# Five small constants, moved eight pieces later in the queue of loads

**Trace summary.** How to read it: one execution, slowest core, us unless ns; L and a number is a source line. 1 busy time by engine, 2 the same in 40 slices (tenths; PEclk the granted TensorE clock), 3 DMA queues, 4 the chain that set the end, 5 groups by cost and what they waited for, 6 DMA issues and landing times.

```text
span 179.0 us, 2310 instructions; the slowest of 8 cores (174.0 to 179.0 us)
## 1 busy us (share of the span) xinstructions
PE 155.9 (87%) x818; PEld 125.9 (70%) x818; DVE 129.2 (72%) x203; ACT 105.0 (59%) x186; POOL 23.1 (13%) x37
## 2 busy tenths in 40 slices
PE   6959999999996899979996945799999999979960
PEld 6846888888774688556952515689888998868850
DVE  0347758583997978899797969999779269876261
ACT  5337697666977745753546390887575156765131
POOL 1000010350460000003300001505100000004010
PEclk9999999999999999999999997899999999999998
DMA  5899999989799571950003981217957714990003
GB/s 119 160 284 356 335 338 326 215 219 319 252 272 353 176 258 49 230 232 4 0 0 116 255 331 29 90 25 220 245 219 194 222 57 124 247 333 3 0 0 117
DMA packets 10810, 32.77 MB, mean 183 GB/s; under 512 B 1712, under 2 KB 2480, under 8 KB 10800
## 3 DMA queue, kind: packets, MB, share of 16 engines
q1 hardware_dynamic: 10512, 32.44, 59.3%
q10 hardware_dynamic: 288, 0.20, 0.3%
HBM read 32.11 MB, written 0.52 MB: 182 GB/s over the span
## 4 chain that ended last, share of the span: by engine, by line
PE 29%; DVE 18%; DMA 18%; SPq 14%; ACT 11%; issue 7%; POOL 1%; POOLq 0%; DVEq 0%; ACTq 0%
DMA raw<-in_pieces 18%; PE ps L800 12%; SPq L587 5%; SPq L615 4%; PE ps L860 4%; ACT prob L974 3%; PE ps L648 3%; SPq L606 3%; DVE ring_a L1082 3%; ACT ring_a L877 3%; PE ps L817 2%; PE ps L757 2%; PE ps L711 2%; DVE ps L1164 1%; SPq L602 1%
## 5 line engine op out<-in xcount | busy, mean ns | idle before, releaser
L655 PE MATMUL ps<-wkb,x_pairs 128*128 128x512 f32 x192 | 46.9, 399 | 2.3 <-DVE x_pairs L1067 2.3
L655 PEld LDWEIGHTS ps<-wkb,x_pairs 128*128 128x128 f32 x192 | 36.0, 191 | 10.5 <-DVE x_pairs L1067 3.2
L1082 DVE TENSOR_TENSOR ring_a<-raw,ring_a 128x1024 fp32r<-128x1024 f32 x19 | 23.6, 1258 | 6.8 <-ACT ring_a L877 6.8
L877 ACT ACTIVATE ring_a<-raw 128x1024 fp32r<-128x1024 f32 x19 | 19.7, 1054 | 6.3 <-DMA raw<-in_pieces 5.5
L800 PE MATMUL ps<-at_near,ring_a 128*128 128x512 f32 x60 | 15.0, 399 | 0.0
L648 PE MATMUL ps<-ring_a,x_pairs 128*128 128x512 f32 x60 | 15.0, 401 | 0.0
L974 ACT ACTIVATE prob<-ps,low 128x1024 f32<-128x1024 f32 x8 | 8.9, 1114 | 9.8 <-DVE low L1164 9.8
L648 PEld LDWEIGHTS ps<-ring_a,x_pairs 128*128 128x128 f32 x60 | 11.0, 188 | 3.1 <-DVE ring_a L1082 0.8
L800 PEld LDWEIGHTS ps<-at_near,ring_a 128*128 128x128 f32 x60 | 10.9, 188 | 2.4
L877 ACT ACTIVATE ahT<-ps 128x512 fp32r<-128x512 f32 x8 | 4.7, 589 | 9.6 <-PE ps L800 9.6
L800 PE MATMUL ps<-at_near,ring_b 128*128 128x512 f32 x36 | 9.0, 400 | 1.3 <-DVE at_far L576 1.3
(11 more groups left out here) (152 smaller groups left out, 302.7 us busy)
## 6 DMA issues: line engine op xcount, KB each, us to landing
raw<-in_pieces SPq DMA_DIRECT2D x39, 512.0 KB, 6.1
raw_early<-in_pieces SPq DMA_DIRECT2D x8, 512.0 KB, 11.3
raw_whole<-in_pieces SPq DMA_DIRECT2D x4, 512.0 KB, 7.8
raw<-in_pieces SPq DMA_DIRECT2D x7, 256.0 KB, 8.4
rope_raw<-in_pieces SPq DMA_DIRECT2D x1, 512.0 KB, 13.2
rope_cos<-in_pieces SPq DMA_DIRECT2D x1, 512.0 KB, 14.1
rope_sin<-in_pieces SPq DMA_DIRECT2D x1, 512.0 KB, 15.4
x_mine<-in_x_own SPq DMA_DIRECT2D x1, 512.0 KB, 7.2
```

Of the source, the lines that this page charges most:

```text
L655: mm = pe.matmul(ps[:, KEY_BANK[t], :], x_pairs[:, t % 4, a, k, t // 4 * P:(t // 4 + 1) * P], wkb[:, b, k, :], start=(k == 0 and n == 0), ...
L877: return nc.scalar.activation(out_, in_, ACT.Copy, scale=scale)
L1082: ins = nc.vector.tensor_tensor(lo, src, hi.bitcast(F32), ALU.subtract)
```

**Old kernel.**

| what | value |
|---|---|
| measured, two runs | 180.74 and 190.78 us |
| the profiled execution | 180.82 us, its span 179.0 us (core 7, the slowest; the others 174.0 to 178.0) |
| busy share of the span | TensorE 87%, VectorE 72%, ScalarE 59%, GpSimd 13% |
| the constants' issues on SyncE | from 19.37 to 26.70 us |
| `wmask`, the last of them | issued at 26.19 us, landed 13.4 us later |
| DMA, GB/s from 28 to 31 and 31 to 33 us | 339, 325 |
| DMA, GB/s from 33, 35, 37 and 39 us on (2 us each) | 180, 150, 234, 246 |
| granted TensorE clock from 28 to 61 us | 1.00 of full speed |

**Reference program.**

```python
h = rmsnorm(x, norm_w[l], NORM_EPS)
proj = jnp.einsum('bsd,de->bse', h, w_in[l])          # 1024 x 1024 by 1024 x 3328
q_a, k_a, v_a, g_a, q_b, k_b, v_b, g_b = jnp.split(proj, SPLITS, axis=-1)
...  # rotary positions on q_a, k_a, q_b, k_b
out_a = sliding_window_sink_attention(q_a, k_a, v_a, sinks[l]) * jax.nn.silu(g_a)
lam = (jnp.exp(jnp.sum(lambda_q1[l] * lambda_k1[l]))
       - jnp.exp(jnp.sum(lambda_q2[l] * lambda_k2[l])) + lambda_init)
out_b = differential_attention(q_b, k_b, v_b, lam, subln_w[l], lambda_init) * jax.nn.silu(g_b)
#   in it: softmax(masked scores 0) - lam * softmax(masked scores 1), times v_b,
#   then rmsnorm with subln_w, times (1 - lambda_init)
x = x + jnp.einsum('bse,ed->bsd', jnp.concatenate([out_a, out_b], -1), w_o[l])
return rmsnorm(x, final_norm_w, NORM_EPS)
```

**Modification.** The loads of pieces 17 to 24 are issued ahead of the five constants rather than behind them. Nothing else is different.

```diff
             for dst, src in ((cos[:], cos_t), (sin[:], sin_t)):
                 sp.dma_start(dst, src).then_inc(table_in, 16)
-            for n in range(BEHIND - 1, BEHIND + 2):
+            for n in range(BEHIND - 1, BEHIND + 10):
                 load(n)
             for dst, src in ((lam_in, lam_t.broadcast_to([P, 4, HD])), (sink[:], sinks), (sub_w[:], subln_w.broadcast_to([P, P])),
                              (mask[:], mask_t), (wmask[:], wmask_t.broadcast_to([P, 2, 2]))):
                 sp.dma_start(dst, src).then_inc(const_in, 16)
-            for n in range(BEHIND + 2, NP_):
+            for n in range(BEHIND + 10, NP_):
                 load(n)
```

**Forecast.** The prediction took VectorE to set the pace around the change, with later slots freed by it too. It summed 180.8 + 5.6 - 0.8 = 185.6 us, and a little for a lower clock, to 186.0 us, range 182.5 to 190.0.

**After the run.** The edit cost 7.6% of the run time.

Eleven runs of the changed kernel took 194.55 to 200.68 us, median 196.92; ten of the kernel before took 180.74 to 193.35 us, median 188.25. The ratio is 1.076 (95% interval 1.059 to 1.094). That ratio sets the four runs of the kernel before that were nearest to its lowest time (180.74 to 182.77 us) against two of the changed one (194.55 and 197.39 us) in which cores had a granted TensorE clock of 0.81 to 0.85, since the changed kernel had no run without such cores.

What follows compares the result with a forecast made beforehand.

Steps and rivals of the forecast that it cites:

- What came earlier: Around `(qb, 1)`: without the constants ahead, piece 17 and the split behind it come about 3.1 us earlier.
- The wait: At the lambda product: last constant lands near 53 us, VectorE stands nearly 9 us, TensorE's transposes start near 55.4 us.
- The issues: On SyncE, behind piece 24: issuing the five constants takes 3 to 7 us.
- The sum: From the lambda product on: start at 53 rather than 47.4 us, 5.6 us late, less 0.8 us won back.
- 0.8 that would be won back: In VectorE's stretch between 47.39 and 59.0 us: its idle 0.84 us is won back.
- The step that failed: Whole kernel: 180.8 + 5.6 - 0.8 = 185.6 us, and a little for a lower clock, giving 186.0 us.
- a little for a lower clock: After the stop: a lower clock adds a little to 185.6 us, with 186.0 us predicted.

**Why the prediction was wrong in its time and right about the wait.**

**The main cause.** The change moves the five constants so far back in the queue that they land after VectorE has reached the lambda product, which waits for all five and stands directly behind the split of `(qb, 1)`. VectorE stood for 7.05 to 9.97 us, TensorE for 4.31 to 7.22 us. Over all recorded runs, cores at full clock (a mean granted clock above 0.9) took a mean of 183.2 us with the change (50 cores) and 177.9 without (174 cores), which is 5.3 us. With the constants just as late, but lambda's steps moved to a place where nothing waits, such cores took 177.3 us (79 cores); with `wmask` alone, 2 KB, behind piece 24 and the other four early, 182.9 us (68 cores); with all five ahead of piece 24 but behind piece 23, 182.4 us (38 cores). That shows the wait as the cause of the delay, and neither the bulk of the constants, nor the new order of transfers, nor the buffer of piece 24 alone. The rest of the distance to the forecast is the clock of pairs of cores, below.

**What came earlier.** The forecast had the `qb` pieces 3.1 us earlier without the constants ahead of them. In the two profiled runs the split of `(qb, 1)` came 2.5 us earlier in the mean of the eight cores, but from 5.2 us earlier (core 4, 46.23 to 41.06) to 1.3 us later (core 5, 42.72 to 44.00). Right in the mean, and no rule for one core.

**The wait.** The forecast had the last constant land near 53 us, VectorE still for nearly 9 us, TensorE's transposes near 55.4. In the profiled run the lambda product came at 50.33 to 53.99 us and the transposes at 52.84 to 56.50. The issues took SyncE 2.3 to 3.1 us (43.32 to 45.65 on core 2) rather than 3 to 7: `sink` had taken 4.29 us before and took 0.43 to 0.74 us here. Right but for that term.

**The sum.** Of 5.6 us of delay less 0.8 that would be won back, 4.8 was forecast; 5.3 was measured at full clock, 4.1 between the low ones (193.5 against 189.4 us, means of 166 and 66 cores). In total that is within half a microsecond to one, and partly by luck: on core 7, whose rows the forecast was worked out from, the lambda product came 3.8 us later rather than 5.6, and on the eight cores 3.8 to 10.1 us later, 6.2 in the mean.

**The step that failed** is the last: adding this to 180.8 us and granting "a little for a lower clock". The forecast was 186.0 us with a range to 190.0, and the median was 196.92. A core at the granted clock of 0.81 takes about 11.5 us more (189.4 against 177.9 in the kernel before), and one pair of such cores, a low pair, sets the time of the kernel. The kernel before had one in 21 of 30 runs, which took 190.89 to 195.26 us, median 192.64; the nine without took 180.10 to 185.56, median 184.24. Its own two first times, 180.74 and 190.78 us, lie 10 us apart in just these two groups, and the forecast took the lower one, near the lowest of all, as the time of before. The changed kernel had low pairs in 27 of 27 runs: 192.64 and the 4.1 us between low cores make 196.7, close to the 196.92. So the term that the forecast put at 0.4 us (186.0 less 185.6) measured 8.4 us between the two groups of runs, and another 3.4 us lay between 180.8 and the middle of the faster group. As a step from one median to the other the forecast of 2.9% was nearly met where both kernels ran on one chip: 191.38 to 197.60 us (3.2%) and 192.66 to 197.68 us (2.6%).

**How much of the clock is the change's doing.** On one chip, 25 of 32 pairs were low with the change, 16 of 44 without, 11 of 32 with the constants late and no stop. So the stop goes with more low pairs. One way for it is seen in traces. After its idle stretch nearly every core drops to a granted clock of 0.50, the 1.2 GHz level, comes back to 1.00 close to its neighbours, and at 61 to 64 us some pairs then fall to 0.81: two pairs in the first trace of the changed kernel, one in a second, one with `wmask` alone late. Four other traces with the stop show no such fall, and the traces without it show none either. The Trainium skill, page "TensorE: Matmul & The Clock Gate", section "What's actually happening", describes the half clock after idleness; the 0.50 above agrees. The same page, section "Seeing it yourself", describes a peak-current limiter that holds a whole die at 13/16 of the clock while the load lasts. The level agrees (0.81). Its reach does not: pairs of cores fell, cores 0 and 1 at 63 us while 2 and 3 of the same die kept 1.00. Nor did it always last as long as the load: a core that fell at 10 us was back at 1.00 at 171 us, with TensorE busy in full.

The mean clocks of the runs without a trace point the same way. In the traces, but for the one with 26 extra matmuls, a pair that fell at 10 to 12 us had a mean clock of 0.814 to 0.826 over the kernel, and one that fell at 61 to 64 us 0.833 to 0.849. In the kernel before no low pair of 33 had a mean above 0.831, and with the constants late and no stop one of 17 had (0.899). In the changed kernel 45 of 83 had, and with `wmask` alone late 7 of 22. Read so, the later fall took 45 of the changed kernel's 108 pairs, and the other 38 compare with the 33 of 120 before. This is a reading of means, not of the moments themselves, and one kernel with a stop speaks against it: with the constants ahead of piece 24, none of 24 pairs was of the later kind.

**What stays open.** Other pairs fell at 10 to 15 us, in a part where the two programs are the same. With TensorE's idle time filled by 26 extra matmuls the clock did not go to 0.50 there in the trace, and still 16 of 24 pairs were low, against 12 of 44 in the kernel before beside it. By their mean clocks at least 11 of the 16 fell early (0.831 or less; a pair seen to fall at 14 us had 0.837); why early falls were more frequent there is not known. With `wmask` alone late, which has the same stop, 17 of 32 pairs were low on one chip and 5 of 24 on another. That the restart of the cores pulls pairs down is thus supported by four falls in traces and by mean clocks, and not shown; that the stop costs 5.3 us at full clock is shown.

**What to carry to other kernels.**

One transfer of 2 KB can hold a kernel as long as all five constants do (182.9 against 183.2 us): what matters is when it lands, and how early in the plan the first engine waits for it. Before moving a load later in the queue, look for the first reader of its semaphore, and move that too; here three tiny steps moved later took the whole loss away (177.3 against 177.9 us without the change). And when two times of the same kernel lie 10 us apart, find out what sets the higher one before adding anything to the lower.

**What the runs showed of the hardware.**

- Granted clocks of 0.81 come to pairs of cores (of 408 pairs in all runs, all but one had both cores on the same side of 0.9; that one had 0.892 and 0.906) and cost this kernel about 11.5 us (189.4 against 177.9 us). The pairs that fell at 10 to 15 us were back at 1.00 by 170 to 174 us; those that fell at 61 to 64 us were at 0.81 until the last few microseconds. A pair at 0.81 goes to 0.50 after an idle stretch and returns to 0.81, not to 1.00.
- Issuing the five constants took SyncE 7.3 us at 19 to 27 us of the kernel before and 2.3 us at 43 us of the changed one (core 2; at most 3.1). `sink`, 2 KB, took 4.29 us in the one place and 0.43 in the other, so the duration of an issue cannot be carried from one place in the queue to another.
- Twelve 128x512 matmuls took 3.00 us at full clock although each is listed with 399 ns: their records overlap, and a filler has to be sized by the group.
